# One sample's queries laid block-diagonally, and one gate tile moved from the prompt steps to the sample cycles

**Profiler page.** How to read it: one execution, slowest core, us unless ns; L and a number is a source line. 1 busy time by engine, 2 the same in 40 slices (tenths; PEclk the granted TensorE clock), 3 DMA queues, 4 the chain that set the end, 5 groups by cost and what they waited for, 6 DMA issues and landing times.

```text
span 1008.6 us, 23419 instructions
## 1 busy us (share of the span) xinstructions
PE 954.2 (95%) x9670; PEld 849.3 (84%) x9670; DVE 528.6 (52%) x1120; ACT 350.3 (35%) x662; POOL 110.7 (11%) x177
## 2 busy tenths in 40 slices
PE   6999999988898898888999999999999999999998
PEld 5777777766666676666899999999999999999997
DVE  4445992477775575645466456454554554422221
ACT  7444452445553322222453333222222222211211
POOL 3330010112104314221000120000000000000000
PEclk8999999999999998989999999999999999999999
DMA  7867796652943699999775222233222330233321
GB/s 231 303 212 251 250 360 196 215 184 93 366 149 114 206 308 334 309 316 316 272 224 141 84 84 84 85 94 92 83 83 85 96 89 21 86 98 97 108 70 34
DMA packets 152885, 172.17 MB, mean 171 GB/s; under 512 B 11600, under 2 KB 116448, under 8 KB 151904
## 3 DMA queue, kind: packets, MB, share of 16 engines
q1 hardware_dynamic: 141712, 149.77, 46.3%
q10 hardware_dynamic: 6112, 15.05, 4.3%
q0 software_dynamic: 4976, 6.17, 2.0%
HBM read 161.74 MB, written 42.63 MB: 203 GB/s over the span
## 4 chain that ended last, share of the span: by engine, by line
PE 76%; DVE 13%; ACT 5%; issue 4%; DMA 0%; ACTq 0%; SPq 0%; DVEq 0%
PE bank L1323 42%; PE bank L1377 9%; PE bank L1470 5%; PE bank L1554 4%; PE bank L1647 4%; DVE buffer L1126 3%; ACT buffer L766 3%; DVE buffer L1111 3%; PE bank L1585 1%; DVE buffer L1097 1%; DVE wqkv_split L963 1%; ACT w_split L713 1%; PE bank L1367 1%; DVE buffer L1041 1%; PE bank L1451 1%
## 5 line engine op out<-in xcount | busy, mean ns | idle before, releaser
L1323 PE MATMUL bank<-x_split,w_split 128*128 128x272 f32 x2016 | 253.6, 288 | 0.0
L1323 PEld LDWEIGHTS bank<-x_split,w_split 128*128 128x128 f32 x2016 | 253.5, 189 | 0.0
L1377 PE MATMUL bank<-wqkv_split,x_split 128*128 128x512 f32 x576 | 140.8, 402 | 4.7 <-ACT buffer L630 4.2
L1084 DVE TENSOR_TENSOR w_split<-buffer,w_split 128x1024 fp32r<-128x1024 f32 x75 | 96.6, 1287 | 83.8 <-ACT w_split L713 81.6
L1377 PEld LDWEIGHTS bank<-wqkv_split,x_split 128*128 128x128 f32 x576 | 108.7, 191 | 32.2 <-issue 6.9
L1323 PE MATMUL bank<-h_split,wd_split 128*128 128x272 f32 x1056 | 134.1, 288 | 0.0
L1323 PEld LDWEIGHTS bank<-h_split,wd_split 128*128 128x128 f32 x1056 | 132.8, 188 | 0.1
L1470 PE MATMUL bank<-x_split,w_split 128*128 128x272 f32 x720 | 114.8, 307 | 3.1 <-issue 1.5
L1470 PEld LDWEIGHTS bank<-x_split,w_split 128*128 128x128 f32 x720 | 98.6, 197 | 22.3 <-issue 18.7
L713 ACT CAST w_split<-buffer 128x1024 fp32r<-128x1024 f32 x75 | 78.5, 1046 | 37.7 <-PE bank L1647 15.1
L963 DVE TENSOR_TENSOR wd_split<-buffer,wd_split 128x1408 fp32r<-128x1408 f32 x16 | 26.0, 1626 | 92.0 <-ACT wd_split L909 92.0
(11 more groups left out here) (217 smaller groups left out, 1071.0 us busy)
## 6 DMA issues: line engine op xcount, KB each, us to landing
buffer<-in_cache_k_fox SPq DMA_DIRECT2D x64, 256.0 KB, 4.8
buffer<-in_cache_v_fox SPq DMA_DIRECT2D x64, 256.0 KB
buffer<-in_w_in SPq DMA_DIRECT2D x12, 1024.0 KB, 6.3
buffer<-in_w_down SPq DMA_DIRECT2D x16, 704.0 KB, 4.7
buffer<-in_w_gate SPq DMA_DIRECT2D x22, 512.0 KB
buffer<-in_w_up SPq DMA_DIRECT2D x22, 512.0 KB
buffer<-in_state_k_dsw SPq DMA_DIRECT2D x40, 256.0 KB, 5.9
buffer<-in_state_v_dsw SPq DMA_DIRECT2D x40, 256.0 KB
```

What stands on the lines that cost most here:

```text
L1084: V.tensor_tensor(WS[:, s % 2, 1], WR[:, s], WS[:, s % 2, 0].bitcast(f32), ALU.subtract).then_inc(wl_ok, 1)
L1323: x = mm(banks[hf][:, 0:HALF], w(a, e), src[:, b, k, hf * HALF:(hf + 1) * HALF], start=(first and n == 0 and e == 0), stop=(last and n == ...
L1377: x = mm(bank[t][:, :], x_tile(a, 4 * kh + k, t), WQs[:, kh, b, k, :], start=(kh == 0 and n == 0 and k == 0), stop=(kh == 1 and n == 2 and ...
```

**Starting point.**

| | us |
|---|---|
| median of 3 runs | 1012.47 (1008.23 to 1013.73) |
| the profiled execution | 1010.35, its span 1008.6 |
| TensorE matmul busy | 954.2 (95%) |
| TensorE weight load busy | 849.3 (84%) |
| VectorE busy | 528.6 (52%) |
| ScalarE busy | 350.3 (35%) |
| GpSimd busy | 110.7 (11%) |

**Reference program.**

```python
qf, kf, vf, logf, qd, kd, vd, ga, gb = project(x, ...)        # RMSNorm, z = h @ w_in (1024 -> 5128), q/k norm, rope on qd, kd
# A: forgetting attention, 8 heads x 64; for a sample: 8 pages of 128 cached tokens and the 4 new ones
s = einsum('bqhd,bkhd->bhqk', q, k_all) * SCALE + c[..., P:, None] - c[:, :, None, :]   # c: running sum of logf
of = einsum('bhqk,bkhd->bqhd', softmax(where(mask, s, -inf)), v_all)
# B: dilated window attention, 8 heads x 64: windows (128, 512, 2048) with dilations (1, 4, 16) over 1024 past tokens
od = dilated_attend(q, kb, vb, idx, valid)
# merge and feed-forward
m = sigmoid(ga) * (of @ w_o_fox) + sigmoid(gb) * (od @ w_o_dsw)
h = x + m @ w_out
y = h + (silu(u @ w_gate) * (u @ w_up)) @ w_down              # u = RMSNorm(h), hidden 2816
```

**Patch.** A sample's scores were made by four row groups of 32 partitions, each with 8 query columns and its own bank. Now the queries of the four groups lie on the diagonal of one 128x32 operand (zero elsewhere), so one matmul over 128 partitions gives all four groups 32 rows in one bank. The score tile is 128 rows by 424 columns instead of 32 used rows by 1,672; row maxima and sums of a head's four groups are brought together through 32x32 transposes. GpSimd lays the queries, eight copies a sample. The bias rows are stored four times as many, and read by one DMA a sample instead of eight. Keys and values are loaded in the order that fits, the values in pieces of four rows. The probabilities take three wide transposes and six narrow matmuls instead of thirteen wide transposes and two narrow. Five gate tiles lay in the prompt steps, now four; each cycle has 66 gate matmuls of filling instead of 60.

```diff
-        GP = 5
-        for e in (4, 4, 4, 4, 4, 4, 4, 4):
+        GP = 4
+        for e in (5, 5, 6, 5, 5, 6):
...
-        FILL0, FILLS, FILL_LAST = (12, 24, 12), (12, 36, 4, 4, 4), (24, 12)
+        FILL0, FILLS, FILL_LAST = (12, 24, 12), (14, 38, 14), (30, 12)
...
-            def fox_values(b, page, n0, n1):
+            def fox_values(b, page, n0, n1, a0=0, a1=4):
                 for n in range(n0, n1):
-                    sp.dma_start(value_rows(b, 0, n), page_of(cv_v, page[n])).then_inc(values_in(b, 0), 16)
+                    dst = V0[n % 4::4] if b == 0 and n >= 4 and a0 else (Vf if b < DB - 1 else GF)[n % 4::4, n - n % 4 + a0:n - n % 4 + a1]
+                    sp.dma_start(dst, page_of(cv_v, page[n]).rearrange("(i a) n -> i a n", a=4)[:, a0:a1]).then_inc(values_in(b, 0), 16)
...
             def fox_rows(b):
-                for h in range(H):
-                    at = 32 * (h // 2) + 4 * (h % 2)
-                    pool.dma_start(Fb[at:at + DS, b % 2], page_rows[b * H + h:b * H + h + 1].to_broadcast([DS, SF])).then_inc(fb_in[b % 2], 16)
+                pool.dma_start(Fb[:, b % 2], page_rows[b * H:b * H + H].rearrange("h a q n -> (h a q) n")).then_inc(fb_in[b % 2], 16)
+
+            def queries(b):
+
+                for k in range(2):
+                    for a in range(4):
+                        g = slice(32 * a, 32 * a + 32)
+                        nc.gpsimd.tensor_copy(QR[g, b % 2, k, :, 0::3, a, :], Q0[g, k, :, :, b, :].rearrange("p j c q -> p c j q")).then_inc(qr_moved, 1)
+                pool.wait_ge(qr_moved, 8 * b + 8)
...
+            pool.wait_ge(qr_zero, 1)
+            pool.wait_ge(qr_ok, 2)
+            queries(0)
+            queries(1)
...
-                act.dma_start(page_rows[:, 0:NPG * PAGE], ncs[0:64]).then_inc(ncs_st, 16)
-                act.dma_start(page_rows[:, NPG * PAGE:SF], ncn[0:64]).then_inc(ncs_st, 16)
+                for q in range(DS):
+                    act.dma_start(page_rows[:, :, q, :], ncs[0:64]).then_inc(ncs_st, 16)
...
                 if u == 6:
                     act.wait_ge(qr_ps, 1)
+                    act.wait_ge(ncs_st, 64)
                     nc.scalar.activation(queries_flat(0), bank[4][:, :], ACT.Copy, scale=HD ** -0.5).then_inc(qr_ok, 1)
...
             def scores(b, k):
...
                 for e in range(4):
                     for c in range(NPAIR):
                         d = 32 * (4 * c + e)
-                        for a in range(4):
-                            x = mm(bank[a][32 * c:32 * c + 8, at:at + 32 * n], QR[32 * a:32 * a + 32, k, e // 2, 2 * c + e % 2, b, :],
-                                   keys[32 * a:32 * a + 32, :, d:d + 32], start=(e == 0), stop=(e == 3))
+                        j = e // 2
+                        x = mm(bank[b % 2][32 * c:32 * c + 32, at:at + 32 * n],
+                               QR[:, b % 2, k, 2 * c + e % 2, 2 * j:2 * j + 2].rearrange("p j a q -> p (j a q)"),
+                               keys[:, :, d:d + 32], start=(e == 0), stop=(e == 3))
                 x.then_inc(sc_ps, 1)
...
-            def probs_T(b, f):
...
-                if f < 3:
-                    for e in range(4):
-                        x = nc.tensor.transpose(bank[5][:, 128 * e:128 * e + 128], S1[:, key_cols(4 * f + e)], ident)
-                else:
-                    nc.tensor.transpose(bank[5][:, 0:128], S1[:, key_cols(NALL - 1)], ident)
-                    for k, at in enumerate((FNEW, DNEW)):
-                        x = nc.tensor.transpose(bank[5][0:DS, 128 + 128 * k:256 + 128 * k], S1[:, at:at + DS], ident)
+            def probs_T(b, k):
...
+                if k == 0:
+                    for f in range(2):
+                        x = nc.tensor.transpose(bank[2][:, 128 * f:128 * f + 128], S1[:, 128 * f:128 * f + 128], ident)
+                    x.then_inc(pT_ps, 1)
+                    return
+                nc.tensor.transpose(bank[3][:, 0:128], S1[:, far_at:far_at + 128], ident)
+                for a in range(4):
+                    mm(bank[3][32 * a:32 * a + 32, 128:160], S1[:, near_at:near_at + 32], own_rows(a), start=True, stop=True)
+                for e, at in enumerate((FNEW, DNEW)):
+                    x = mm(bank[3][0:DS, 160 + 32 * e:192 + 32 * e], S1[:, at:at + DS], own_rows(0), start=True, stop=True)
                 x.then_inc(pT_ps, 1)
```

More of the change, by code:

```diff
@@ L31 @@
 NALL = NPG + NDW
-SF, SD = NPG * 128 + DS, DS + NDW * 128
-FNEW, DNEW = NPG * 128, SF
-SCOLS = DNEW + SD
+FQ, DQ = NPG * 32 + DS, DS + NDW * 32
 KD = KF // 2
@@ L104, in program @@
         SEL = cur[0]
-        put([1024])
+        put([4 * FQ])
         lfall = put([NPG + 1, DB, H], SEL)
[L107 to L110, removed]
+        ncs = put([4, FQ], SEL)
+        Q0 = put([2, 2, NPAIR * 2, DB, DS], SEL)
+        Fb = put([2, FQ], C_TRI)
+        dswb = put([DQ], C_TRI + 2 * FQ)
+        onr = put([2, 128], C_TRI + 2 * FQ + DQ + 4)
         WDr = put([2, KD, 128], C_TRI)
         epsc = put([1])
-        ncn = put([DS])
         gains = put([4, HD])
@@ L137, in program @@
         put([512])
-        mrow, mneg, rsum, ri = [a[:, 0:2].rearrange("p a b -> p (a b)") for a in (mx, negm, rs, rinv)]
-        mxs = put([10], MXat)
+        mxs = put([2, 3], MXat)
         GF = KX[:, 1:]
@@ L180, in program @@
         Vn = [put([W], KNat), put([W], Z + 33640)]
-        QR = put([2, 2, NPAIR * 2, DB, 8], Z + 2048)
+        QR = put([2, 2, NPAIR * 2, 4, 4, DS], Z + 2048)
         VnL = [put([W], Z + 2048 + W * k) for k in range(2)]
         GD = put([NDW + 1, W], Z + 28416)
-        S1 = put([SCOLS], Z + 31488)
+        S1 = put([FQ + DQ], Z + 31488)
+        SQ = put([8, 32], Z + 31920)
         PT = put([NALL + 2, 32], Z + 33160)
@@ L219, in value_new @@
             return Vn[k] if b < DB - 1 else VnL[k]
[L221 to L225, removed]
+        FNEW, DNEW = NPG * 32, FQ
+        fox_cols = S1[:, 0:FNEW].rearrange("p (f i c) -> p f i c", f=2, c=4)
+        far_at, near_at = FQ + DS + 32, FQ + DS
+        peak, peak_T, mneg_T, mneg, psum_, psum_T, ri_T, ri = [SQ[:, n] for n in range(8)]
         TO = (0, 1, 4, 2, 3)
-        GP = 5
+        GP = 4
         HALF_STEPS = [0]
-        for e in (4, 4, 4, 4, 4, 4, 4, 4):
+        for e in (5, 5, 6, 5, 5, 6):
             HALF_STEPS.append(HALF_STEPS[-1] + e)
@@ L388, in page_of, with near, key_source @@
                 return a[ds(r, 1)].rearrange("a g n -> (a g) n")
[L390 to L393, removed]
+            def near(a, b):
+                return a[b, 0:512].rearrange("(g r) n -> g r n", r=16)[:, 0:4, :]
+            def key_source(b, ch, page):
+                if ch < NPG:
+                    return page_of(ck_v, page[ch]).rearrange("(i a) n -> a i n", a=4)
+                if ch == NPG:
+                    return near(sk_v, b)
+                return sk_v[b, 512:1024].rearrange("(i c a) n -> c a i n", c=4, a=4)[ch - NPG - 1]
             def key(b, ch, page):
-                src = page_of(ck_v, page[ch]) if ch < NPG else window(sk_v, b, ch - NPG)
-                sp.dma_start(key_rows(b, ch), src).then_inc(k_in[ch], 16)
-            def fox_values(b, page, n0, n1):
+                sp.dma_start(key_rows(b, ch), key_source(b, ch, page)).then_inc(k_in[ch], 16)
+            def fox_values(b, page, n0, n1, a0=0, a1=4):
                 for n in range(n0, n1):
-                    sp.dma_start(value_rows(b, 0, n), page_of(cv_v, page[n])).then_inc(values_in(b, 0), 16)
+                    dst = V0[n % 4::4] if b == 0 and n >= 4 and a0 else (Vf if b < DB - 1 else GF)[n % 4::4, n - n % 4 + a0:n - n % 4 + a1]
+                    sp.dma_start(dst, page_of(cv_v, page[n]).rearrange("(i a) n -> i a n", a=4)[:, a0:a1]).then_inc(values_in(b, 0), 16)
             def other_values(b):
@@ L406, in other_values @@
                     sp.dma_start(value_new(b, 1)[0:DS], vds_v[b, PAST - DS:PAST]).then_inc(values_in(b, 1), 16)
-                for d in range(NDW):
-                    sp.dma_start(value_rows(b, 1, d), window(sv_v, b, d)).then_inc(values_in(b, 1), 16)
+                dst = Vd if b < DB - 1 else GD
+                sp.dma_start(dst[:, 0], near(sv_v, b)).then_inc(values_in(b, 1), 16)
+                sp.dma_start(dst[:, 1:NDW], sv_v[b, 512:1024].rearrange("(p a) n -> p a n", a=4)).then_inc(values_in(b, 1), 16)
             def gate_weights(n):
@@ L426, in _ @@
             for ch in range(NPG):
-                sp.dma_start(key_rows(0, ch), page_of(ck_v, page0[ch])).then_inc(k_in[ch], 16)
+                sp.dma_start(key_rows(0, ch), key_source(0, ch, page0)).then_inc(k_in[ch], 16)
             gate_weights(3)
@@ L431, in _ @@
             for d in range(NDW):
-                sp.dma_start(key_rows(0, NPG + d), window(sk_v, 0, d)).then_inc(k0_in, 16)
+                sp.dma_start(key_rows(0, NPG + d), key_source(0, NPG + d, page0)).then_inc(k0_in, 16)
             fox_values(0, page0, 0, 4)
-            fox_values(0, page0, 5, NPG)
+            fox_values(0, page0, 4, NPG, 1, 4)
```

(146 more changed lines are left out.)

15 lines of the change are left out of this document (2 added, 13 removed).

**Predicted.** The prediction took DMA loads of keys and values to bound the sample cycles, so most of TensorE's gain would not reach the end. It summed 4 us (prompt) + 8 (full cycles) + 5 (last cycle, start) = 17 us: 995 us, range 978 to 1007.

**After the run.** The edit cost 14.8% of the run time.

| | us |
|---|---|
| before, median of 4 runs | 1011.82 (1008.23 to 1013.73) |
| after, median of 4 runs | 1161.05 (1160.24 to 1161.96) |
| ratio | 1.148, 95% interval 1.1446 to 1.1514 |
| span of the profiled execution after | 1159.7 |

The page of the kernel after: TensorE, its granted clock and DMA by slices of 29 us, the packets, the scores and the key transposes.

The account below looks back on a forecast made before the run.

Parts of the forecast that it names:

- DMA bounds the sample cycles: Slices 14 to 18: DMA engines 90% busy or more at 308 to 334 GB/s, so a shorter cycle soon waits for keys and values.
- The term for faster loads: Full sample cycles: values in pieces of four rows allow some 5% of 160 us, 8 us off.
- The scores were to fall: Sample cycles: block-diagonal queries make 2,048 score matmuls 512 of about 57 ns, busy time 46.0 to 29 us, 17 us less.
- the moved tile: Prompt steps: one gate tile fewer removes a weight split and 48 gate matmuls from the chain, 4 us off the prompt stage.
- the last cycle and the start: End and start of the sample cycles: about 5 us off, allowed beside the gain in the full cycles.
- The other side as it was told: Sample cycles: GpSimd's eight query copies and the wait for bias rows cost about 3 us each, 1,020 us; slower given 0.05.

**Why the prediction was wrong.**

The prediction was 995 us (978 to 1,007), and the kernel took 1,161 us instead of 1,012.

**The main cause.** The changed kernel loads a sample's keys in the order `(i a) n -> a i n` with a = 4, and a load whose outermost count is 4 ran on 4 of the 16 DMA engines: four or five packets were under way at a time. In stretches with hardly anything but these key loads 0.27 to 0.29 of the engines were busy at 101 to 103 GB/s; 13 key loads held the queue 25.6 us instead of 7.6; weights and values came behind them; and the cycle was 44 us instead of some 23. With 16 in place of the 4, and the rows still strided, the kernel took 1,024 us: 137 of the 149 us. With 8 it took 1,065 us. The kernel before with this key order alone took 1,177 us. The small packets that close the loads fit 4, 8 and 16 for each of the 96 loads: 8,432, 8,816 and 9,584 in all. A slow read of the strided rows does not explain it: a 2 KB packet took 92 ns in the changed kernel and 95 ns before.

The Trainium skill states this ("DMA: Bandwidth & Descriptors", section "Why a DMA increments its semaphore by 16 and not by 1"): the number of engines is the largest up to 16 that divides the slowest dimension (other than 1) of both sides, and of a load issued from SyncE, as these are, only these engines post a closing write. This case agrees with it: 0.27, 0.55 and 0.97 of the engines busy for 4, 8 and 16, and 4 and 12 more small packets a load for 8 and 16 than for 4.

**The step that failed.** The prediction saw that DMA bounds the sample cycles, by 308 to 334 GB/s at nine tenths busy. It then took the bytes as the only thing that mattered, carried that rate over to the new loads, and even took 8 us off the cycles for faster ones. The new order of the keys was part of the change and was not costed; in place of that gain the loads cost some 160 us, as the runs with other orders of the keys show. A bound that lies on DMA has to be worked out again as soon as a load's pattern changes.

**The term for faster loads.** Those 8 of the 17 us that were forecast were to come from values that move in pieces of four rows. With the keys strided on 16 engines, the kernel took 1,023.5 us with the old value loads put back and 1,024.3 us with the pieces (1.0121 and 1.0142 of the kernel before, on two chips): no gain can be told. That is not the whole answer. With the keys in page order no run put the old values back, and there the sample stretch moved 312 GB/s at 0.90 busy, against 293 at 0.90 before; a piece of 8 KB took 334 ns, 84 ns for each 2 KB, against 95 ns before. So the gain that this term stood for was not shown and not ruled out; what failed was to leave the keys out of it.

**The stride.** With the keys in page order, on the same 16 engines and in equally many packets, the kernel took 999.5 us instead of 1,024.3, and a 2 KB packet 94 ns instead of 128. So the order of the rows costs about 25 us besides the count of 16 engines. Taken step by step the change is 137 us for the count of 4, 25 us for the stride and 12.7 us off for the rest, together 149 us; the runs were not all on one chip, where the kernel before took 1,009.8 to 1,012.2 us, so each part is good to 2 or 3 us.

**What held.** With the keys in page order the rest of the change is a gain of 12.7 us (0.9894 of before, 0.9867 to 0.992), against 17 foreseen, but not by the terms as they were told. (In that run, as in those with 8 and 16 outermost, the biases no longer fit the order of the keys: the work is the same, the sample outputs are not, so it is no finished kernel.) The scores were to fall from 46.0 to 29 us of busy time. At full clock a sample took 2.15 + 1.51 us, 29.3 for 8; in that run they took 37.9 us, since many first groups ran at the lower clock after a wait, and the idle time before them did not shrink (23.3 us, 19.9 before). The prompt stage (its first transposes to its last gate matmuls) went from 135.1 to 133.5 us (181.32 to 316.43 before, 179.64 to 313.15 after): 1.6 us for the moved tile, not 4. The sample cycles, from there to the first merge matmul, gave 9.5 us with the keys in page order; 13 were foreseen, 8 for faster loads and 5 for the last cycle and the start.

**The other side as it was told.** The prediction's way to a slower kernel was 3 us a cycle for GpSimd's query copies, 1,020 us. The copies are there (2.71 us for eight), but with only the key order put back the kernel gains, and the scores waited for them 1.6 us in the whole run, so they are not what made it slow.

What stays open: why the kernel still took 1,102 us with each key load issued as four loads of 32 rows, in the same order and with as many closing packets as 16 engines would post. An issue took 0.47 to 0.51 us there, which gives 128 GB/s, and the loads landed 1.9 us after it; that the issue is the limit was not tried by itself. Why the strided rows take longer was not tried either.

**What to carry to other kernels.**

When a change turns the order of a load, read its outermost count as well as its bytes: the busy share of the DMA engines in a stretch with that load alone, times 16, is about the number of engines at work at a time. It is low when a load has few engines (0.27 here), and also when loads come too slowly (0.45 with 48 small ones a sample), so look at the outermost count too. Here it paid to keep the rows in the order of memory, as the load was the bound, and the order that the rest needs has to be made elsewhere; splitting the loads to get the engines back gave 59 us where 16 outermost gave 137. A gain on an engine that is not the bound shows only once the bound is kept.

**What the runs showed of the hardware.**

- Key loads of 256 KB with 4, 8 and 16 outermost kept 0.27, 0.55 and 0.97 of the DMA engines busy and moved 101, 167 and 253 GB/s. Mostly 4 or 5, 8 or 9, and 16 or 17 packets were under way, and the small packets rose by 4 and by 12 a load.
- Equally many packets on as many engines differ by the order of the rows: 273 GB/s at 0.95 busy in a 16 x 8 order, 312 GB/s at 0.90 busy in page order, over the whole sample stretch; a 2 KB packet took 128 and 94 ns.
- Small loads were issued at about two a microsecond on the SP queue, and landed 1.9 us later: 32 of 64 KB in 16.37 us, with the DMA engines 0.45 busy.
- TensorE's clock falls in idle stretches, and the next work pays for it. In the changed kernel the granted clock was 0.52 with 0.00 us busy between 460 and 466 us, near the lower of its levels (1.2 GHz). With the keys in page order, 32 score matmuls took 4.07 us at a granted clock of 0.50 after a wait of 3.92 us, and 2.15 us at 1.00 after one of 0.61 us.
